# Uneven token ownership across eight cores in a two-layer streaming encoder

## What was changed

Core 0 owns 46 tokens and cores 1 to 7 own 30. One program serves all, so it has 60 gathers in layer 0 and 46 in layer 1. A table `dead` in the inputs adds 65536 to the row numbers of token slots that a core does not use; such rows lie outside the expert table and the indirect DMA leaves them out. In layer 0 these are 7 pairs of tokens on core 0, in layer 1 8 pairs on the other cores, each in both halves. They are placed between used pairs. Layer 1 now has an output window of 64 columns instead of 32. It convolves the last 46 of them, and clears the rest. Its experts are summed in two PSUM banks of 32 tokens, and the bank of the first tokens is finished and scaled within the loop. The rows of half 0 in layer 1 are turned after the second half's scores rather than before them.

```diff
-OWN = SEQ // CORES
+OWN = (46,) + (30,) * (CORES - 1)
 WIN = 94
-OUT0 = (30, 62)
+OUT0 = (30, 30)
 Z0 = (0, 30)
-PEER0 = (32, 62)
+PEER0 = (34, 48)
+def mixed(pairs, idle, lead):
+    used, order = list(range(idle, pairs)), []
+    order, used = used[:lead], used[lead:]
+    step = len(used) / (idle + 1)
+    for n in range(idle):
+        order += used[round(n * step):round((n + 1) * step)] + [n]
+    return order + used[round(idle * step):]
+def front(pairs, idle):
+    order = []
+    for n in range(idle):
+        order += [idle + 2 * n, idle + 2 * n + 1, n] if 3 * idle < pairs else [idle + n, n]
+    return order + [p for p in range(idle, pairs) if p not in order]
+IDLE = ((max(REACH + r for r in OWN[1:]) - OWN[0]) // 2, (OWN[0] - 32) // 2 + 1)
+PAIR_COUNT = tuple((WIN - p0) // 2 for p0 in PEER0)
+PAIR_ORDER = ((mixed(PAIR_COUNT[0], IDLE[0], 7), mixed(PAIR_COUNT[0], IDLE[0], 0)),
+              (mixed(PAIR_COUNT[1], IDLE[1], 7), front(PAIR_COUNT[1], IDLE[1])))
+NO_EXPERT = 65536.0
+EXTRA = WIN - PEER0[1] - 32
...
-            half, pair = divmod(i, PAIRS[l])
+            half, turn_ = divmod(i, PAIRS[l])
+            pair = PAIR_ORDER[l][half][turn_]
...
                             bass.IndirectOffsetOnAxis(ap=idx[:, half, pair:pair + 1],
-                                                      axis=0)).then_inc(gather_full[n % GBUF], 16)
+                                                      axis=0), bounds_check=EXPERTS - 1,
+                            oob_is_err=False).then_inc(gather_full[n % GBUF], 16)
...
-                    units = [(j, t) for j in range(4 * g, 4 * g + 4) for t in range(0, s, CONV_T)]
+                    units = [(4 * g + i, 1, t, CONV_T) for i in range(4) for t in range(0, s, CONV_T)]
+                    if l == DEPTH - 1:
+                        few = D // (TAPS * EXTRA)
+                        units = ([(4 * g + i, 1, CONV_T, CONV_T) for i in range(4)]
+                                 + [(4 * g + i, few, CONV_T - EXTRA, EXTRA) for i in range(0, 4, few)])
...
-                    dve.tensor_copy(idx[:, half, 0:PAIRS[l]],
-                                    ps[:, PICK_BANK, half * 32:half * 32 + PAIRS[l]]).then_inc(idx_ready, 1)
+                    dve.tensor_tensor(idx[:, half, 0:PAIRS[l]],
+                                      ps[:, PICK_BANK, half * 32:half * 32 + PAIRS[l]], dead[:, l, 0:PAIRS[l]],
+                                      ALU.add).then_inc(idx_ready, 1)
...
                 project(l, Q1, h2, 0)
-                if l == DEPTH - 1:
-                    pe.wait_ge(ident4_ready, 1)
-                    turn_picks(0)
                 turn(l, Q1)
                 scores(1)
...
-                if l < DEPTH - 1:
-                    turn_picks(0)
+                turn_picks(0)
                 turn_gates(0)
...
+                    else:
+                        region, at_ = REGION[i], 63 - col % 32
+                        for q in range(4):
+                            last = pe.matmul(ps[q * 32:(q + 1) * 32, V_BANK + region, 0:256],
+                                             wz[:, n % NWZ, at_:at_ + 32],
+                                             gather[:, n % GBUF, D + q * 256:D + (q + 1) * 256],
+                                             start=(region not in REGION[:i]), stop=(i == REGION_LAST[region]))
```

More of the change, by code:

```diff
@@ L91 @@
 NVEC = V_FG + KD
-NINPUT = NVEC + (KD + 1) * WIN + 64 * len(WINDOWS)
+NINPUT = NVEC + (KD + 1) * WIN + 64 * len(WINDOWS) + 32 * DEPTH
 def build(nc, inputs_dram, rows_dram, weights, experts, out):
@@ L109, in build @@
         mask = inputs[:, NVEC + KD * WIN:NVEC + (KD + 1) * WIN]
-        inv = inputs[:, NVEC + (KD + 1) * WIN:NINPUT].rearrange("p (w t) -> p w t", w=len(WINDOWS))
+        inv_flat = inputs[:, NVEC + (KD + 1) * WIN:NINPUT - 32 * DEPTH]
+        inv = inv_flat.rearrange("p (w t) -> p w t", w=len(WINDOWS))
+        dead = inputs[:, NINPUT - 32 * DEPTH:NINPUT].rearrange("p (l n) -> p l n", l=DEPTH)
         ident = sb("ident", [P, P])
@@ L159, in build @@
         rows_in = product[0:4, 1, 512:1024]
-        squares = sb("squares", [P, 1])
-        x_rows, lanes, token_mean = vecs[:, 0:256], vecs[0:4, 256:384], mean_w[:, :]
+        squares = sb("squares", [P, 2])
+        x_rows, lanes, token_mean = vecs[:, 0:512], vecs[0:4, 512:640], mean_w[:, :]
         red = sb("red", [P, WIN])
@@ L178, in build @@
         fin = flat[:, 4 * D:4 * D + 256]
+        y_early, scaled_early, fin_early = product[:, 1, 512:768], product[:, 1, 768:1024], product[:, 1, 512:768]
         T_BANK, X_ROWS_BANK, MEAN_BANK, ADA_BANK = 4, 5, 6, 7
@@ L195, in build @@
         ident2_ready = sem("ident2_ready")
-        ident4_ready = sem("ident4_ready")
+        early_ready = sem("early_ready")
         c_ready = sem("c_ready")
@@ L301, in slot_of @@
         def slot_of(l, i):
-            half, pair = divmod(i, PAIRS[l])
+            half, turn_ = divmod(i, PAIRS[l])
+            pair = PAIR_ORDER[l][half][turn_]
             return half, pair, FIRST[l] + 2 * pair
+        REGION = [0 if slot_of(DEPTH - 1, i)[2] >= 32 else 1 for i in range(TOKENS[DEPTH - 1])]
+        REGION_LAST = [max(i for i, r in enumerate(REGION) if r == region) for region in range(2)]
+        EARLY_AT = REGION_LAST[1] + 3
         def gathers_done(n):
@@ L330, in build @@
         TAIL = [(1, "ada", v, k) for _, v in BATCHES[6] for k in range(STEPS)]
-        TAIL_AT = {58: TAIL[0:1], 59: TAIL[1:2], 60: TAIL[2:4], 61: TAIL[4:5]}
+        TAIL_AT = {56: TAIL[0:1], 57: TAIL[1:2], 58: TAIL[2:4], 59: TAIL[4:5]}
         block = ctx.enter_context(nc.Block())
@@ L350, in _ @@
             sp.wait_ge(fin_ready, 1)
-            sp.dma_start(out[:, :], fin).then_inc(out_done, 16)
-            sp.wait_ge(out_done, 16)
+            sp.dma_start(out[:, 0:256], fin).then_inc(out_done, 16)
+            sp.wait_ge(out_done, 32)
         @block.gpsimd
@@ L381, in _ @@
                     pool.wait_ge(sig_raw, l * 2 + g + 1)
+                    if z0 and g == GLU0:
+                        pool.memset(u[:, :, 0:z0], 0.0)
+                        pool.drain()
                     v = sig[:, 4 * g:4 * g + 4, z0:]
@@ L387, in _ @@
                 lo = o0 - POOL_BACK
+                if lo < z0:
+                    pool.memset(p_z[:, :, lo:z0], 0.0)
+                    pool.drain()
                 pool.tensor_tensor(p_z[:, :, lo:], p_z[:, :, lo:],
@@ L416, in _ @@
                     half, pair, _ = slot_of(l, i)
-                    if pair == 0:
+                    if i % PAIRS[l] == 0:
                         pool.wait_ge(idx_ready, 2 * l + half + 1)
@@ L535, in _ @@
                         act.wait_ge(x_rows_mm, 1)
-                        act.activation(x_rows, ps[:, X_ROWS_BANK, 0:256], ACT.Copy)
+                        act.activation(x_rows, ps[:, X_ROWS_BANK, :], ACT.Copy)
                     if g == Q1:
@@ L579, in _ @@
             act.wait_ge(mean_mm, DEPTH * 4 + 1)
-            act.activation(root[:, 0:1], ps[:, MEAN_BANK, 0:1], ACT.Sqrt, bias=eps[:, 0:1]).then_inc(root_ready, 1)
+            act.activation(root[:, 0:2], ps[:, MEAN_BANK, 0:2], ACT.Sqrt, bias=eps[:, 0:1]).then_inc(root_ready, 1)
+            act.wait_ge(early_ready, 1)
+            act.activation(fin_early, scaled_early, ACT.Copy, scale=rs[:, 1:2])
+            act.drain()
+            act.dma_start(out[:, 256:512], fin_early).then_inc(out_done, 16)
         @block.vector
@@ L586, in _ @@
             dve.tensor_tensor(ident2[:, :], ident[:, 0:64], ident[:, 64:128], ALU.add).then_inc(ident2_ready, 1)
-            dve.drain()
-            dve.tensor_tensor(ident4[:, :], ident2[:, 0:32], ident2[:, 32:64], ALU.add).then_inc(ident4_ready, 1)
             dve.wait_ge(inputs_in, 16)
@@ L649, in _ @@
                     take_mod(6)
+                    dve.memset(conv[:, :, 0:CONV_T - EXTRA], 0.0)
                 for g in (GLU0, GLU1):
@@ L658, in _ @@
                     dve.drain()
-                    units = [(j, t) for j in range(4 * g, 4 * g + 4) for t in range(0, s, CONV_T)]
-                    for first in range(0, len(units), 2):
-                        taps = [product[:, b, 0:CONV_T * TAPS].rearrange("p (t i) -> p t i", i=TAPS) for b in range(2)]
-                        for b, (j, t) in enumerate(units[first:first + 2]):
-                            at_ = u[:, j, o0 - REACH + t:o0 - REACH + t + CONV_T]
-                            windows = bass.AP(tensor=at_.tensor, offset=at_.offset,
-                                              ap=[at_.ap[0], (1, CONV_T), (1, TAPS)])
-                            w = vecs[:, l * VL + V_CW + j * TAPS:l * VL + V_CW + (j + 1) * TAPS]
-                            dve.tensor_tensor(taps[b], windows, w.unsqueeze(1).broadcast_to([P, CONV_T, TAPS]), ALU.mult)
+                    units = [(4 * g + i, 1, t, CONV_T) for i in range(4) for t in range(0, s, CONV_T)]
@@ new lines, in _ @@
+                    if l == DEPTH - 1:
+                        few = D // (TAPS * EXTRA)
```

(84 more changed lines are left out.)

## What the kernel has to compute

```python
for l in range(2):                                   # x: 256 tokens x 1024 channels
    sh1, sc1, g1, sh2, sc2, g2 = split(silu(c) @ ada_w[l] + ada_b[l], 6)
    h = rmsnorm(x, norm1_g[l]) * (1 + sc1) + sh1
    za, zb, zp, zg = split(h @ w_in[l] + b_in[l])
    u = causal_depthwise_conv(za * sigmoid(zb), conv_w[l])   # 31 taps
    a = silu(layernorm(u + conv_b[l])) @ w_conv_out[l]
    b = grouped_linear(trailing_means(zp, (2, 4, 8, 16)) - zp) * pool_scale[l]
    gA, gB = sigmoid(zg)
    x = x + g1 * ((gA * a + gB * b) @ w_out[l] + b_out[l])

    h = rmsnorm(x, norm2_g[l]) * (1 + sc2) + sh2
    # 8 heads: two top-16 searches over 128 keys, then the best 16 of 256 sums
    expert, gate = route(h @ wq[l], keys[l])         # 8 x 16 experts of 16384 a token
    act = gelu(u_tab[l][expert] . h)
    x = x + g2 * sum(gate * act * v_tab[l][expert])
return rmsnorm(x, final_g)
```

## The kernel as it stood

| what | before |
|---|---|
| median of 3 runs | 698.95 us (697.04 to 700.03) |
| the profiled execution | 698.88 us, span 697.1 us on the slowest core (core 7); all cores 692.3 to 697.1 us |
| busy, core 7 | PE 456.9 us (66%), DVE 269.4 us (39%), ACT 132.2 us (19%), POOL 114.7 us (16%) |
| DMA | 230.15 MB, mean 330 GB/s, busy share 0.98 to 1.00 in nearly every stretch up to 680 us |
| weights, gathers | 124 transfers of 1024 KB; 94 gathers |
| chain that ended last | DMA 64% (gathers 45%, ring 19%), PE 22%, DVE 6%, ACT 3% |
| granted TensorE clock, core 7 | mean 0.762; 0.50 from 640 to 680 us |

### Its profile

The page is one execution under the profiler, slowest core; times in us unless marked ns, Lnnn a source line. Parts: engine busy times, 40 slices in busy tenths (PEclk is TensorE's granted clock), DMA queues, the critical chain, the costliest instruction groups (busy, mean ns, idle before and its releaser), DMA issues.

```text
span 697.1 us, 6989 instructions; the slowest of 8 cores (692.3 to 697.1 us)
## 1 busy us (share of the span) xinstructions
PE 456.9 (66%) x2514; PEld 164.6 (24%) x2514; DVE 269.4 (39%) x585; ACT 132.2 (19%) x437; POOL 114.7 (16%) x147
## 2 busy tenths in 40 slices
PE   1579986775942646766666655667796463875675
PEld 0224422221431211211211211112233221331221
DVE  1024990213377222322232423332384356434343
ACT  3001132302011111111111211222126112222222
POOL 1000051000021211222212312310013003223220
PEclk9769997688865666676766997999998766587555
DMA  8999999999999999999999999999999999999993
GB/s 270 345 341 339 346 323 346 337 338 346 334 335 338 336 336 340 345 334 333 337 331 342 344 343 333 334 341 330 301 342 340 336 334 344 339 334 331 329 339 139
DMA packets 31865, 230.15 MB, mean 330 GB/s; under 512 B 3540, under 2 KB 3668, under 8 KB 4056
## 3 DMA queue, kind: packets, MB, share of 16 engines
q1 hardware_dynamic: 18008, 130.17, 54.9%
q0 software_dynamic: 13680, 98.57, 42.2%
q10 hardware_dynamic: 144, 0.97, 0.5%
HBM read 229.57 MB, written 0.13 MB: 330 GB/s over the span
## 4 chain that ended last, share of the span: by engine, by line
DMA 64%; PE 22%; DVE 6%; ACT 3%; issue 3%; SPq 1%; DVEq 1%; POOL 0%; ACTq 0%
DMA gather<-in_experts,idx 45%; DMA ring<-in_weights 19%; PE ps L940 13%; PE ps L1108 4%; DVE product L843 2%; PE ps L901 1%; PE ps L955 1%; SPq L347 1%; PE ps L1087 1%; PE ps L1028 1%; ACT wz L574 1%; ACT rows_sb L483 1%; ACT acts L567 0%; POOL gather L423 0%; DVE red L622 0%
## 5 line engine op out<-in xcount | busy, mean ns | idle before, releaser
L843 DVE SCALAR_TENSOR_TENSOR product<-gather,ps 128x1024 f32<-128x1024 f32 x94 | 114.8, 1221 | 239.0 <-DMA gather<-in_experts,idx 236.6
L1108 PE MATMUL ps<-gather,wz 128*32 128x256 f32 (+1 forms) x504 | 121.1, 695 | 122.3 <-ACT wz L574 122.3
L940 PE MATMUL ps<-ring,gather 128*32 128x256 f32 (+2 forms) x768 | 151.3, 569 | 26.9 <-DMA ring<-in_weights 15.0
L423 POOL DMA_INDIRECT gather<-in_experts,idx x93 | 87.8, 944 | 396.9 <-PE ps L1108 251.7
L1087 PE MATMUL ps<-h_rows,sel 128*128 128x512 f32 x188 | 91.6, 580 | 0.0
L940 PEld LDWEIGHTS ps<-ring,gather 128*32 128x32 f32 (+2 forms) x768 | 53.0, 145 | 115.3 <-issue 85.8
L901 PE MATMUL ps<-ring,c_act 128*32 128x256 f32 x768 | 66.1, 481 | 14.6 <-DMA ring<-in_weights 14.6
L567 ACT ACTIVATE acts<-dots 128x1 f32<-128x1 f32 x94 | 19.1, 203 | 295.4 <-DVE product L843 295.4
L1108 PEld LDWEIGHTS ps<-gather,wz 128*32 128x32 f32 (+1 forms) x504 | 20.7, 147 | 175.1 <-ACT wz L574 173.1
L1087 PEld LDWEIGHTS ps<-h_rows,sel 128*128 128x128 f32 x188 | 38.4, 253 | 80.3 <-issue 45.3
L483 ACT ACTIVATE rows_sb<-ps 128x512 f32<-128x512 f32 (+2 forms) x21 | 12.3, 586 | 157.8 <-PE ps L940 154.1
(11 more groups left out here) (138 smaller groups left out, 219.3 us busy)
## 6 DMA issues: line engine op xcount, KB each, us to landing
ring<-in_weights SPq DMA_DIRECT2D x124, 1024.0 KB, 32.7
gather<-in_experts,idx POOLq DMA_INDIRECT x93, 21.8
inputs<-in_inputs ACTq DMA_DIRECT2D x1, 951.0 KB, 9.9
out_x<-gather SPq DMA_DIRECT2D x1, 128.0 KB, 1.8
gather<-in_experts,idx_single POOLq DMA_INDIRECT x2, 16.5
product<-in_rows SPq DMA_DIRECT2D x1, 8.0 KB
```

The source lines that it names most:

```text
L423: pool.indirect_dma_start(gather[:, n % GBUF, :], None, experts[l][:, :], bass.IndirectOffsetOnAxis(ap=idx[:, half, pair:pair + 1], axis=0 ...
L843: dve.scalar_tensor_tensor(product[:, 0, :].rearrange("p (b n) -> p b n", b=2), gather[:, n % GBUF, 0:D].rearrange("p (b n) -> p b n", b=2 ...
L940: last = pe.matmul(ps[part * count:(part + 1) * count, bank, 0:width], src[:, k, at_:at_ + count], ring[:, slot, w:w + width], start=(k == 0),
L1108: last = pe.matmul(ps[q * s:(q + 1) * s, V_BANK, 0:width], wz[:, n % NWZ, 63 - col:63 - col + s], gather[:, n % GBUF, D + q * width:D + (q ...
```

## A guess before measuring

The DMA queues were taken as the bound, at 330 GB/s. First gather about 600 us, first pass 620, 46 passes of 2.0 us (92 us) and 5 us at the end gave a 717 us span; forecast 716 us, range 702 to 730.

## Measured

Change in run time: +5.3%.

The changed kernel takes 735.42 us (median of 4 runs, 733.04 to 735.78) against 698.0 us before (4 runs, 696.82 to 700.03): a ratio of 1.053, 95% interval 1.049 to 1.056. It is 37 us slower.

What follows compares the result with a forecast made beforehand.

Steps and rivals of the forecast that it cites:

- two gathers less bring layer 1 forward by 6.3 us: Layer 0: two gathers fewer per core let layer 1 start 6.3 us earlier.
- 8 us more before the queries: Layer 1 before the query product: weight products, evictions and norms going from 32 to 64 columns add 8 us.
- The convolution's 8 us: Layer 1's convolution: 14 more columns in eight groups, four pairs of products and reduces, add about 8 us on the path.
- The ten microseconds from the query product to the first gather: Layer 1 takes layer 0's 64-wide form: 32.8 us instead of 22.7 for this stretch, plus 10 us.
- the time from there to the first pass: Layer 1, first gather to first pass: 20 us with doubled routing, instead of 16.4 us.
- the passes: 92 us forecast: Layer 1: 46 passes instead of 32, at 2.0 us each (between 1.7 and 2.3), take 92 us.
- TensorE still does an empty pass's work: Layer 1, cores 1 to 7: each of 16 empty passes still costs TensorE 1.08 + 1.22 us at a low clock.
- where I had 16: Layer 1 before the query product: about 8 us for the convolution and 8 us for products, evictions and norms.
- 600 forecast: Layer 1's first gather moves from 579.6 to about 600 us.
- The idle queues, forecast at 15 us: Weights' transfers end near 584 us, first gather about 600: some 15 us of idle queues, more than was saved.
- Core 0, forecast near 710: Core 0, with 46 real gathers in layer 1 after a similar gap, ends near 710 us.

## Review

### Why the time rose, and where the prediction was wrong

**The main cause.** The change makes layer 1's window twice as wide on every core, and so delays the moment from which layer 1 can gather, with nothing else left to transfer. On core 7 the first gather moved from 579.6 to 611.3 us and the queues idled for 37 us. The wide window, put into the equal split of tokens, cost 25.5 us (721.99 against 696.45 us on the same chip, ratio 1.037). The second cause is the 16 passes without rows on cores 1 to 7: with them taken out the changed kernel took 713.99 us (ratio 1.026; the 1.053 with them is from another session), and the passes 78.9 us, against 91.9 us with them on the same chip and 93.4 us in the changed kernel's profile; 14 such passes added to the kernel before cost 8 us (1.011). The 14 further columns of the convolution are third: 5.7 us on the way to the query product (91.4 against 85.7 us). On another chip the window with the saved gathers cost 10.5 us (717.05 against 706.56 us), and the empty passes and the 14 columns together 14.9 us more (731.9 us).

**One edit was not tested alone.** With the wide window the rows of half 0 are also turned later, behind the second half's scores. On core 7 the changed kernel had the row list ready at 608.24 us, and TensorE turned it at 609.91; with the equal split these were 599.59 and 601.96 us. So the new order explains at most 1.7 to 2.4 us of the delay. VectorE's work from the first scores to the row list grew from 9.6 us before to 16.1 us.

**That two gathers less bring layer 1 forward by 6.3 us** held: its input was ready 8.0 us earlier on core 7 and 5.6 us in the median of cores 1 to 7, and two kernels on one chip, with 62 and with 60 gathers in layer 0, differ by 5.5 us in that median. A single core says little here: with the same work up to there core 7's input was ready between 475.2 and 486.4 us. The saving was not lost; it was outweighed. Against the wide window with all its gathers (721.99 us), the kernel with four gathers less and no empty pass took 713.99 us on the same chip, although it convolved 14 columns more.

**The step that failed** is the term "8 us more before the queries" for the wider window. It measured 17.8 us (from the input to the query product 68.3 us before, 86.1 us with the wide window alone). I had put products, evictions and norms into one estimate and priced the products too low: TensorE spent 40.8 us on products with the weights in that stretch before and 55.9 us with the wide window, 15.0 us more at the same granted clock (0.86 and 0.87). The convolution's projection took 5.31 us with 32 columns and 9.60 us with 64, and 10.81 us in the changed kernel. The output projection hardly counts: before, it took 8.0 us from its first product to its last, waiting for weights in between, and with 64 columns 8.8 us in one piece.

**The clock** was a term that I left out. In the profiled execution it was 0.78 of full in the stretch to the query product, which took 97.1 us (0.66 from 540 to 580 us, so partly at 1.2 GHz); with the same work up to there it took 91.4 us at 0.87 without the empty passes, and 90.6 us at 0.85 when the changed kernel ran again. What decides the level there stays open.

**The convolution's 8 us** were 5.7 on the path; VectorE's busy time ahead of the query product did grow by 8.1 us (47.9 against 39.8 us). **The ten microseconds from the query product to the first gather** were right in size: 33.5 us for a forecast of 32.8. So was the time from there to the first pass (20 forecast, 20.8 measured), and the passes: 92 us forecast, 93.4 measured. There the reason, that TensorE still does an empty pass's work, was right as well: VectorE waited 55.1 us for gathered rows before and 9.5 us after, and 21.6 us for TensorE's spreading of the hidden rows instead of 1.2. An empty pass also holds one of the seven buffers, and a gather is issued only when the pass seven before it is done, so the queues fell to 216 GB/s; with the empty passes gone they ran at 341.

**The sum.** On core 7: -8.0 (input) + 28.8 (to the query product) + 10.8 (to the first gather) + 4.3 (to the first pass) - 1.1 (passes) + 0.6 (end) = 35.4 us. The 28.8 us are 17.4 for the window (85.7 us with the saved gathers, 68.3 before), 5.7 for the convolution and 5.7 that came with the clock, where I had 16. I had forecast 717 us for the span of 732.5: 11 of the missing 15.5 us lie ahead of the first gather (600 forecast, 611.3 measured). The idle queues, forecast at 15 us, measured 37: besides the later gather, the weights' transfers ended near 577 us and not 584. Direction and mechanism held, the size was half: a rise of 17 us forecast, 37 measured; 735.42 us lies outside the range of 702 to 730. Core 0, forecast near 710, ended at 704.3 us: its share was not the problem.

### What to carry to other kernels

One program for cores with unequal shares costs every core the widest window and the longest loop; work that is skipped by the DMA is not skipped by the engines, nor by the buffers it occupies. A byte saved in a kernel bound by transfers is worth its time only while the queues stay full, so look first for the moment at which the stream runs out, and at the chain of work that must end before the next transfers can be asked for. When a tile grows from 32 to 64 columns, take the duration of a whole group of products from a stage that is already that wide, and count the evictions and norms apart.

### What the runs showed of the hardware

Core 0 drew more while core 1 rested. With the empty passes taken out, core 0 gathered at 407 GB/s from 580 to 600 us, while core 1 moved 1 GB/s; in the kernel before both ran at 330 to 343 GB/s from 540 to 620 us. Core 0, then core 1:

```profile
580.00:600.00 20.00, 16.42 (x166) 6.94 (x158) 12.50 (x20) 6.27 (x27) 9.22 (x10) 0.98 1.00 407
```

```profile
580.00:600.00 20.00, 14.55 (x106) 6.39 (x102) 11.67 (x55) 2.51 (x5) 0.00 (x0) 0.98 0.00 1
```

The other way round, core 1 moved weights at 423 GB/s from 540 to 560 us while core 0 moved 58. In the changed kernel core 0 reached 418 GB/s from 640 to 660 us beside 200 GB/s on core 1. The DMA share of the faster core was 1.00 or 1.01 in all of these, as it was in the stretches at 340 GB/s: it does not tell the two apart. The Trainium skill, "Perfetto Trace Analysis", section "Roofline", gives 358 GB/s as a core's share while both cores of a pair use the memory, and about 435 GB/s as the limit of one core's 16 DMA engines when it is alone; the trace agrees with both sides of it (about 340, and 407 to 423).

An indirect gather whose rows all lie outside the table still took GpSimd about the time of a full one: in the changed kernel the issues took 988 ns in the median (105 on core 5, 16 of them empty) and none under 984 ns, against a median of 936 ns in the kernel before, whose gathers have no bounds check.
